# Lengths of queries and keys through logarithms in the decay exponents, with the order of the projections changed

## The edit

The queries and keys are no longer scaled to unit length. The reciprocal length of a key goes into beta and, as half the logarithm of its squared length, into the exponents of the decay; the length of a query is left out of the products, and enters only the epsilon of the last RMS norm (`o_eps`). The step `lengths` is gone: 16 PE matmuls that spread the reciprocal lengths over partitions, and DVE's four products with them. The step `norms` keeps its 16 matmuls, now with `squares` as the weights and one column of ones as the moving operand in place of 128. The squares are made on POOL in eight pieces during the qkv projections, where DVE made them in one instruction after them. The decay functions, `scalars` and `decay` move from between the qkv projections to behind them, among the xc projections, and the z projections move from the front of the five groups to their end, behind the attention queries (qm). The steps `scores`, `tokens`, `lx0`, ... now follow gc 1, gc 2, gc 3, ..., one behind each unit; before, `scores` followed xc 1 and `tokens` xc 3. One hunk that only names semaphores is left out.

```diff
--- before.py
+++ after.py
@@ -81,7 +81,7 @@
 MIXER_SLOTS = (
     [("kv", 0), ("kv", W)]
     + [("in", C_QKV + W * n) for n in range(3)]
-    + [("in", c) for c in (C_Z, C_XC, C_GC, C_GB, C_QM)]
+    + [("in", c) for c in (C_XC, C_GC, C_GB, C_QM, C_Z)]
     + [s for b in (2, 1, 0) for s in (("in", C_GL + D * b), ("in", C_GL + D * b + W), ("br", b))]
     + [("wo", 0), ("wo", W)]
 )
@@ -89,7 +89,7 @@
 
 
 GDN_STEPS = (
-    ["scalars", "decay", "norms", "lengths", "scores", "tokens"]
+    ["norms", "scalars", "decay", "scores", "tokens"]
     + ["lx0"] + [f"{half}{n}" for n in range(1, LEVELS) for half in ("lx", "xlx")]
     + ["kcum"]
     + [f"{half}{n}" for n in range(T // CHUNK) for half in ("vnew", "state")]
@@ -108,19 +108,19 @@
     order += [("km", 0), ("ln", 0, 0), ("prep", 4), ("prep", 5), ("ln", 0, 1), ("prep", 6), ("km copy",), ("prep", 7), ("prep", 8)]
     order += [("hT", t, j) for t in range(NT) for j in range(2)] + [("prep", 9), ("vm", 0), ("prep", 10), ("vm", 1), ("cols",)]
     order += [("ab split",)]
-    order += [("qkv", 0), ("qkv", 1), ("ab", 0), ("qkv", 2), ("abT", 0), ("qkv", 3), ("decay functions",)]
-    order += [("qkv", 4), ("qkv", 5), ("log decay",), ("qkv", 6), ("qkv", 7)] + [("g", "scalars"), ("qkv", 8), ("qkv", 9), ("g", "decay")]
-    order += [("qkv", 10), ("qkv", 11)]
-    g = [s for s in GDN_STEPS if s not in ("scalars", "decay", "olen", "onorm")]
-    long = [(kind, n) for kind in ("z", "xc", "gc", "gb", "qm") for n in range(4)]
-    order += [long.pop(0) for _ in range(2)]
+    order += [("qkv", 0), ("qkv", 1), ("ab", 0), ("qkv", 2), ("abT", 0)] + [("qkv", n) for n in range(3, 12)]
+    order += [("decay functions",), ("g", "norms")]
+    g = [s for s in GDN_STEPS if s not in ("norms", "scalars", "decay", "olen", "onorm")]
+    long = [(kind, n) for kind in ("xc", "gc", "gb", "qm", "z") for n in range(4)]
+    at = {("xc", 1): [("log decay",)], ("xc", 2): [("g", "scalars")], ("xc", 3): [("g", "decay")]}
     for unit in long:
-        order += [unit]
-        if unit not in (("xc", 0), ("xc", 2)):
+        order += [unit] + at.get(unit, [])
+        if unit[0] != "xc" and unit != ("gc", 0):
             order += [("g", g.pop(0))]
         if unit[0] == "qm":
             order += [("score", unit[1])] + ([("soft", unit[1] - 1)] if unit[1] else [])
-    order += [("soft", H - 1)]
+        if unit == ("z", 0):
+            order += [("soft", H - 1)]
     attention = [("pT", 0), ("pT", 1), ("ym", 0), ("pT", 2), ("ym", 1), ("pT", 3), ("ym", 2), ("ym", 3)]
     for n in range(KD):
         order += [("gate", 2, n)]
@@ -231,11 +231,12 @@
         ids_o = tiny.used
         g_log, ea = tiny.new(NT, H), tiny.new(H)
         gcum, bexp, kend_s = tiny.new(NT, H), tiny.new(NT, H), tiny.new(NT, H)
+        beta_k = t_a
         chunk_decay = tiny.new(NPB, 2)
         ids, cnt, ext, ext2 = tiny.at(ids_o, ITEMS), *(tiny.at(ids_o + ITEMS + n, 1) for n in range(3))
         assert ids_o + ITEMS + 3 <= tiny.used
         o_ss, o_rs = tiny.new(NPB), tiny.new(NPB)
-        inv_norm = tiny.new(NT, 2 * H)
+        o_eps, log_k = tiny.new(NT, H), tiny.new(NT, H)
 
 
 
@@ -446,9 +447,9 @@
         for name in GDN_STEPS:
             gp += name not in ("vnew0", "olen")
             GP[name] = gp
-            ga += {"lx0": 0, "decay": 3, "norms": 1, "tokens": 1, "kcum": 1, "olen": 1}.get(name, 1 if name.startswith(("lx", "state")) else 0)
+            ga += {"lx0": 0, "decay": 3, "norms": 2, "tokens": 1, "kcum": 1, "olen": 1}.get(name, 1 if name.startswith(("lx", "state")) else 0)
             GA[name] = ga
-            gd += {"lx0": 1, "scalars": 1, "decay": 1, "norms": 1, "lengths": 1, "scores": 1, "tokens": 1, "olen": 2, "kcum": 1, "vnew0": 0, "state3": 0}.get(
+            gd += {"lx0": 1, "scalars": 1, "decay": 1, "norms": 1, "scores": 1, "tokens": 1, "olen": 2, "kcum": 1, "vnew0": 0, "state3": 0}.get(
                 name, 1 if name.startswith(("xlx", "vnew", "state")) else 0)
             GD[name] = gd
 
@@ -469,12 +470,12 @@
                 a.activation(kend_s, kend_s, ACT.Exp).then_inc(g_act, 1)
                 a.activation(decayT, decayT, ACT.Exp).then_inc(g_act, 1)
             elif name == "norms":
+
                 act.wait_ge(g_pe, GP["norms"])
-                for t in range(NT):
-                    for n in range(2):
-                        ins = a.activation(inv_norm[:, t, 4 * n:4 * n + 4], ps[4 + 2 * t + n][:, 0::P], ACT.Sqrt,
-                                           bias=eps_rms[:, 0:1])
-                ins.then_inc(g_act, 1)
+                a.activation(log_k, ps[5][:, 0:NPB].rearrange("p (t h) -> p t h", t=NT), ACT.Ln,
+                             bias=eps_rms[:, 0:1]).then_inc(g_act, 1)
+                act.wait_ge(g_act, GA["norms"] - 1)
+                a.activation(beta_k, log_k, ACT.Exp, scale=-0.5).then_inc(g_act, 1)
             elif name == "tokens":
 
                 act.wait_ge(g_pe, GP["tokens"])
@@ -499,7 +500,7 @@
                 a.copy(o_tok[rows, c // 2, :], ps[6][rows, :]).then_inc(g_act, 1)
             elif name == "olen":
                 act.wait_ge(g_dve, GD["state3"] + 1)
-                a.activation(o_rs, o_ss, ACT.Sqrt, bias=eps_rms[:, 0:1], scale=1.0 / DH).then_inc(g_act, 1)
+                a.activation(o_rs, o_ss, ACT.Sqrt).then_inc(g_act, 1)
 
         def pt4(h):
             return pT[:, 2 * (h % 2):2 * (h % 2) + 2, :]
@@ -519,7 +520,15 @@
             def chunk_T(a, p):
                 return a[:, p % H, (p // H) * P:(p // H + 1) * P]
 
-            if name == "scalars":
+            if name == "norms":
+
+                pe.wait_ge(squared, 2 * H)
+                pe.wait_ge(h_split, 2 * NT)
+                for n in range(2 * H):
+                    for t in range(NT):
+                        at = t * H + n % H
+                        ins = mm(ps[4 + n // H][:, at:at + 1], squares[:, n, t * P:(t + 1) * P], ones[:, 0:1], start=True, stop=True)
+            elif name == "scalars":
 
                 pe.wait_ge(g_dve_scal, 1)
                 pe.wait_ge(consts, 3)
@@ -528,27 +537,13 @@
             elif name == "decay":
 
                 pe.wait_ge(g_dve, GD["scalars"])
-                pe.wait_ge(h_split, 2 * NT)
                 for p in range(NPB):
                     mm(out4(p), spread(g_log, p // H, p % H), block_upper[:], start=True, stop=True)
                 for p in range(NPB):
-                    ins = mm(out4(NPB + p), spread(beta, p // H, p % H), ident[:], start=True, stop=True)
-            elif name == "norms":
-                pe.wait_ge(g_dve_sq, 1)
+                    ins = mm(out4(NPB + p), spread(beta_k, p // H, p % H), ident[:], start=True, stop=True)
+            elif name == "scores":
                 pe.wait_ge(g_dve, GD["decay"])
-                pe.wait_ge(g_act, GA["decay"])
-                for t in range(NT):
-                    for n in range(2 * H):
-                        ins = mm(out4(t * 2 * H + n), squares[:, n, t * P:(t + 1) * P], ones[:], start=True, stop=True)
-            elif name == "lengths":
-
-                pe.wait_ge(g_dve, GD["norms"])
-                for n in range(2 * H):
-                    for t in range(NT):
-                        ins = mm(ps[4 + n // 2][:, (n % 2) * T + t * P:(n % 2) * T + (t + 1) * P],
-                                 spread(inv_norm, t, n), ident[:], start=True, stop=True)
-            elif name == "scores":
-                pe.wait_ge(g_dve, GD["lengths"])
+                pe.wait_ge(g_act, GA["decay"] - 2)
                 for p in range(NPB):
                     for rows in CHUNK_ROWS:
                         mm(out_c(4, rows, p), chunk_T(kT, p)[:, rows], chunk_T(kT, p)[:, rows], start=True, stop=True)
@@ -603,6 +598,8 @@
                 c = int(name[5:])
                 t, rows, others = c // 2, CHUNK_ROWS[c % 2], CHUNK_ROWS[1 - c % 2]
                 pe.wait_ge(g_dve, GD[f"vnew{c}"])
+                if c == 0:
+                    pe.wait_ge(g_act, GA["kcum"])
                 new = vnew if c else u_tok[:, 0, :].rearrange("p (h n) -> p h n", h=H)
                 for h in range(H):
                     ins = mm(ps[6][others, h * DH:(h + 1) * DH], decayTc[rows, t * H + h, :], new[rows, h, :],
@@ -630,39 +627,34 @@
 
             ident_8 = chunk_ident[:].rearrange("p (a n) -> p a n", a=1).broadcast_to([P, NPB, CHUNK])
 
-            if name == "scalars":
+            if name == "norms":
+
+                v.wait_ge(g_pe, GP[name])
+                d.tensor_scalar(o_eps, ps[4][:, 0:NPB].rearrange("p (t h) -> p t h", t=NT), RMS_EPS, RMS_EPS * DH,
+                                ALU.add, ALU.mult).then_inc(g_dve, 1)
+            elif name == "scalars":
+                v.wait_ge(g_act, GA["norms"])
+                step(d.tensor_tensor(beta_k, beta_k, beta, ALU.mult))
                 v.wait_ge(g_pe, GP[name])
                 step(d.tensor_copy(gcum, ps[3][:, 0:NPB].rearrange("p (t h) -> p t h", t=NT)))
-
```

(47 more changed lines are left out.)

## The computation

```python
qkv = silu(causal_depthwise_conv(qkv, conv_qkv))
q, k, v = split(qkv, 3)
q = l2_normalize(heads(q)) * (GDN_HEAD_DIM ** -0.5)   # x * rsqrt(sum(x*x) + RMS_EPS)
k = l2_normalize(heads(k))
g = -(exp(a_log) * softplus(a + dt_bias))
beta = sigmoid(bt)
...
# per chunk of 64 tokens
g_cum = cumsum(g)
decay = exp(where(causal, g_cum[:, None] - g_cum[None, :], -inf))
kk = where(strict, einsum(k * beta, k) * decay, 0)
rhs = concat([v * beta, k * beta * exp(g_cum)])
sol = triangular_solve(kk + eye, rhs)
u, k_cum = sol[..., :dv], sol[..., dv:]
qk = einsum(q, k) * decay
q_dec = q * exp(g_cum)
k_end = k * exp(g_cum[-1] - g_cum)
# the state passes from chunk to chunk
v_new = u - k_cum @ state
o = q_dec @ state + qk @ v_new
state = state * exp(g_cum[-1]) + k_end.T @ v_new
...
o = o * rsqrt(mean(o*o) + RMS_EPS) * gdn_norm * silu(z)
```

## Where the time went without the edit

| what | before |
|---|---|
| time, median of 3 | 1257.62 us |
| the profiled execution: its time / its span | 1255.7 us / 1254.0 us |
| PE busy | 1213.0 us (97%) |
| DVE busy | 390.5 us (31%) |
| ACT busy | 243.5 us (19%) |
| POOL busy | 148.7 us (12%) |
| HBM read | 451.64 MB |

### Profiler output for the unedited kernel

How to read it: one execution, slowest core, us unless ns; L and a number is a source line. 1 busy time by engine, 2 the same in 40 slices (tenths; PEclk the granted TensorE clock), 3 DMA queues, 4 the chain that set the end, 5 groups by cost and what they waited for, 6 DMA issues and landing times.

```text
span 1254.0 us, 17233 instructions
## 1 busy us (share of the span) xinstructions
PE 1213.0 (97%) x7155; PEld 613.1 (49%) x7155; DVE 390.5 (31%) x768; ACT 243.5 (19%) x402; POOL 148.7 (12%) x106
## 2 busy tenths in 40 slices
PE   8999999999999999999999999999999999999995
PEld 8999999998733333333333333333333333333332
DVE  6675633335522222222222222222222222222224
ACT  5764354544210000000000000000010000000001
POOL 7454323555100000000000000000000000000000
PEclk9999999999999999999999999999999999999999
DMA  9644231875899999999999999999999999999994
GB/s 335 221 148 143 70 136 67 330 292 201 353 409 429 428 429 428 427 429 429 429 428 429 429 429 428 429 428 430 428 429 427 427 427 428 429 427 428 428 427 198
DMA packets 53388, 453.45 MB, mean 362 GB/s; under 512 B 6925, under 2 KB 7002, under 8 KB 28762
## 3 DMA queue, kind: packets, MB, share of 16 engines
q1 hardware_dynamic: 53338, 452.71, 87.0%
HBM read 451.64 MB, written 1.05 MB: 361 GB/s over the span
## 4 chain that ended last, share of the span: by engine, by line
PE 78%; DMA 8%; SPq 5%; DVE 3%; ACT 3%; issue 2%; POOL 0%; DVEq 0%; ACTq 0%
PE bank L1419 29%; PE bank L1491 15%; DMA late<-in_w_gate_up_dram 8%; PE bank L1209 6%; SPq L807 5%; PE bank L1210 5%; PE bank L1211 5%; PE bank L1504 4%; PE bank L1390 4%; PE bank L1405 2%; PE bank L1479 1%; ACT late L1181 1%; ACT w_hi L1069 1%; PE bank L1499 1%; DMA raw<-in_w_mem_kv_dram 0%
## 5 line engine op out<-in xcount | busy, mean ns | idle before, releaser
L1419 PE MATMUL bank<-late 128*64 128x512 f32 x1536 | 343.5, 595 | 5.4 <-DMA late<-in_w_gate_up_dram 5.4
L1491 PE MATMUL bank<-late 128*64 128x512 f32 x1024 | 229.6, 601 | 6.0 <-ACT late L1181 6.0
L1419 PEld LDWEIGHTS bank<-late 128*64 128x64 f32 x1536 | 106.7, 137 | 223.2 <-issue 209.6
L1491 PEld LDWEIGHTS bank<-late 128*64 128x64 f32 x1024 | 71.3, 138 | 142.4 <-issue 128.6
L1209 PE MATMUL bank<-act_hi,w_hi 128*128 128x256 f32 x448 | 129.5, 289 | 1.9 <-DVE early L1699 1.4
L1210 PE MATMUL bank<-act_lo,w_hi 128*128 128x256 f32 x448 | 125.8, 281 | 0.0
L1211 PE MATMUL bank<-act_hi,w_lo 128*128 128x256 f32 x448 | 125.7, 281 | 0.0
L1834 DVE TENSOR_SCALAR late<-bank 128x512 f32<-128x512 f32 x32 | 22.1, 692 | 308.9 <-PE bank L1419 308.9
L1419 PE MATMUL bank<-raw,late 128*64 128x512 f32 x512 | 116.7, 598 | 1.5 <-DMA raw<-in_w_gate_up_dram 1.5
L770 POOL TENSOR_TENSOR w_lo<-raw,w_hi 128x1024 fp32r<-128x1024 f32 x33 | 81.9, 2483 | 102.1 <-ACT w_hi L1069 102.0
L1209 PEld LDWEIGHTS bank<-act_hi,w_hi 128*128 128x128 f32 x448 | 84.3, 188 | 4.1 <-DVE early L1699 2.0
(11 more groups left out here) (321 smaller groups left out, 1186.4 us busy)
## 6 DMA issues: line engine op xcount, KB each, us to landing
late<-in_w_gate_up_dram SPq DMA_DIRECT2D x96, 2048.0 KB, 37.1
late<-in_w_down_dram SPq DMA_DIRECT2D x64, 2048.0 KB, 36.5
raw<-in_w_gate_up_dram SPq DMA_DIRECT2D x32, 2048.0 KB, 35.2
raw<-in_w_in_dram SPq DMA_DIRECT2D x8, 2048.0 KB, 9.0
early<-in_w_in_dram SPq DMA_DIRECT2D x6, 2048.0 KB, 8.1
raw<-in_w_br_dram SPq DMA_DIRECT2D x3, 2048.0 KB, 7.6
raw<-in_w_mem_kv_dram SPq DMA_DIRECT2D x8, 512.0 KB, 11.2
raw<-in_w_o_dram SPq DMA_DIRECT2D x1, 2048.0 KB, 8.5
```

Source lines behind the costliest of these rows:

```text
L1419: ins = mm(bk[64 * c:64 * c + 64, :], x_slotT[:, k % 4, 64 * (k // 4):64 * (k // 4) + 64], w[:, kk, at + 512 * c:at + 512 * (c + 1)], star ...
L1491: ins = mm(ps[3][64 * c:64 * c + 64, :], hidT[:, kk, 64 * q:64 * q + 64], w[:, kk, c * 512:(c + 1) * 512], start=(q == 0 and kk == 0), sto ...
```

## Timing with the edit

Run time stayed within half a per cent, up by 0.5%.

The changed kernel took 1262.53 us (median of 8 runs, 1260.13 to 1263.56) against 1256.51 us for the kernel before on the same chips: 6.0 us slower, a ratio of 1.005 (95% interval 1.0041 to 1.0059). The profiled executions span 1261.7 and 1254.0 us.

What follows compares the result with a forecast made beforehand. The prediction took PE to bound the mixer: 3.6 us saved on lengths and 1.4 us on convolution taps, 2.8 us added at tokens, in sum -2.2 us, giving 1255.4 us, between 1251.5 and 1259.0.

Steps and rivals of the forecast that it cites:

- the removed spreading of the lengths: Mixer, step lengths: 16 PE matmuls in 32 records removed, 3.57 us on the chain saved.
- The wait at tokens: Between scores and tokens: one projection fills half of DVE's 5.57 us, so PE waits about 2.8 us.
- The sum: Whole kernel: -3.6 - 1.4 + 2.8 = -2.2 us, a time of about 1255.4 us.
- the slower side: Between qkv 11 and gc 1: late ACT casts plus wait at scores, some 8 us waits, 1260.8 us; slower chance 0.13.
- The one-column sums: Sums of squares: next to nothing saved, 3.7 us against 3.57 us, as loading the weights sets their pace.
- The waits for the convolution taps: PE's waits for the taps: freed by moving squares off DVE and decay work out of qkv, 1.4 us at most.
- The later steps: Steps after tokens: they find about the same neighbours as before, with no term in the sum.
- what PE loses in the mixer: Mixer to experts: microseconds PE saves or loses should reach the end almost one for one.

## Review

### Why the prediction was wrong

**The main cause.** PE waited 5.3 us in front of the token transposes for DVE's products with the scores, and then ran at half the clock, so that the transposes took 3.32 us where they had taken 1.68 us. Together that is about 7 us of PE, more than the 3.5 us that the removed spreading of the lengths gave back. Half of the wait is the order: one projection where there were two between scores and tokens. In the kernel before, that shift of the steps alone, with the arithmetic untouched, made PE wait 2.6 us there and cost 6.0 us in all (1261.55 against 1255.58 us); by its trace 2.8 us were lost before the transposes, 1.6 us in them and 2.1 us later. The other half is DVE's late start: a 128x8 product in front of the products with the scores was held for 1.71 us by a subtract on POOL. With a second projection and early decay functions the kernel took 1258.70 us; with that product and a small copy put behind the products as well it took 1253.48 us, 2.1 us less than the kernel before on the same chips. Moving the product alone was not run.

**The wait at tokens: foreseen, at half its size.** The prediction took the 5.6 us that DVE needs between the scores and the transposes, let the one projection fill half of it, and put the wait at the rest: "half of that gap, about 2.8 us. So PE should wait about 2.8 us there". This step failed. The mechanism was right and the gap was still 5.6 us, but in the kernel before DVE stood idle for 2.51 us until the scores came, and the forecast carried that readiness over. In the new order decay comes late, and the 128x8 product that waits for its exponentials stands between the scores and the products with them. (In the kernel before it was held by POOL for 2.33 us, at a place where PE waited for nothing.) DVE began 2.7 us late, 2.0 us of it in this product and the small copy behind it, the rest in a weight piece and two gc products, and 2.8 became 5.3 us. Adding a projection without mending DVE gave 0.7 us of it back, because the added piece's subtract on POOL held DVE's last product for 2.15 us more; moving the two small DVE operations back then took the wait from 4.6 to 0.6 us.

**The clock: left out.** The sum counted each wait once. In the wait of 5.3 us at tokens and behind a wait of 1.9 us at scalars the granted clock fell from 2.4 to 1.2 GHz; the next work took 1.6 us and 1.5 us longer. The page of the Trainium skill on TensorE, "TensorE: Matmul & The Clock Gate", Part 1, calls the low rate the default state and activity what releases it. The trace agrees for the longer wait: PE was busy in 0.81 us of the 6 us from 106 to 112 us, in which the clock fell. So a wait can cost more than its own length. It need not: a wait of 2.16 us that ended at 297.4 us left the clock of the kernel before at 1.00, and what decides between the two is open.

**The wait at scalars.** Only the sentence on the slower side named it (ACT's casts late as the steps are "crowded between qkv 11 and gc 1", some 8 us of waits against 5 us saved, 1260.8 us, where its own sum gives 1260.6). The late casts came true; that its time is near the outcome is luck, for it saw the wait at scores, where PE did not wait at all, and not the 5.3 us at tokens. ACT ran the decay functions and the logarithms in one go from 76.8 to 82.5 us, three table loads of 1.28 us among them; the casts came late, and DVE's 128x8 addition of the log decay was held for 2.33 us by POOL. PE waited 1.9 us. Putting the decay functions back among the qkv projections removed that wait, but the clock then fell earlier, behind the sums of squares, and the kernel still took 1260.69 us against 1255.58 us.

**What held.** The removed spreading of the lengths was 3.5 us of PE. The one-column sums took the same 3.48 us as the 128-column sums, so the columns do not set their pace; that fits the loads of the weights, as the prediction had it. That they may also bring the clock down was not foreseen (with the wide sums put back the kernel took 1252.09 us against 1253.48 us, intervals that overlap). The waits for the convolution taps fell by 0.8 us where 1.4 us was the most. The later steps did find about the same neighbours, except that PE waited 1.5 us and not 0.5 us for the first branch projection. And what PE loses in the mixer does reach the end: 7.9 us late at the first expert, 7.7 us more in the span.

**What stays open.** The squares on POOL and the z projections behind the attention queries were not undone by themselves. A kernel that keeps both is faster than the kernel before (1253.48 against 1255.54 us), so the loss does not need them; what each costs or saves is not known.

### What to carry to other kernels

When steps of a dependent chain are moved among filler work, count for each step how much filler stands between its producer and its consumer, and when the producing engine is really free to begin, not only how long it works. Small VectorE operations with both operands in SBUF do not belong in front of a hand-over while GpSimd runs long tensor operations; put them behind it. A wait of TensorE on a path that it bounds costs its own length, and in some of these traces 1.5 to 1.6 us more in slower matmuls behind it.

### What the runs showed of the hardware

A DVE operation with two operands in SBUF stood still while a POOL tensor operation that had begun before it ran, whatever its own size: a 128x8 product and a 128x8 addition took 1.71 and 2.33 us beside POOL subtracts, and such a product 0.16 us away from them; a 128x512 pair took 3.44 us and not 1.29 us. DVE products with one operand in a PSUM bank ran beside the same POOL subtracts at their usual time (two in 1.40 us at 104.45 us, during a subtract of 103.64 to 106.14 us). The Trainium skill, "SBUF — State Buffer", section "SBUF: two separate sides", states this as an exclusive lock on a port pair, for DVE operations with two SBUF inputs against a GpSimd operation that reads SBUF, held for the whole instruction. The traces agree: the two held 128x8 operations ended 0.02 us behind the end of the POOL operation, and the pair 0.55 us behind it. In the eight traces 66 DVE products, sums and differences of two SBUF operands began while a POOL product or subtract ran, and none ended before it. A copy with one SBUF operand was held too: 128x16 numbers took 1.08 us beside a POOL product, to 0.03 us behind its end, in the kernel of 1253.48 us, and 0.18 us away from one.

The clock fell to half rate at or behind the one-column f32 matmuls with no wait just before them (0.79 granted over 76 to 84 us in two runs, 0.59 in another, where PE was busy throughout). It stayed at 1.00 over the same stretch with 128 columns, but also in two runs with one column in which the decay functions came later; so the columns alone are not shown to be the cause.
